# Sums of squares added up on VectorE first, GpSimd's squares later, adaLN units regrouped: one step of an eight-core hybrid encoder trunk

## The chip, the cores and the metric

The kernel runs as one program on the 8 cores of a Trainium2 chip. The cores don't talk to each other: each one computes 128 tokens of the prompt and one of the 8 sample streams, and recomputes what it needs of the tokens before its own. The metric is the device time of the slowest core in microseconds.

A core has TensorE (PE; PEld are its weight loads), VectorE (DVE), ScalarE (ACT), GpSimd (POOL) and SyncE (SP), which issues the transfers. Work on one engine goes in order; between engines the program waits on semaphores.

## What is computed

One layer with two sub-layers, each between RMS norms that are modulated by vectors computed from a condition c (adaLN):

```python
ada = cs @ w_ada + b_ada                       # cs = silu(c)
sh1, sc1, gt1, sh2, sc2, gt2 = split(ada, 6)
h = rmsnorm(x, g_pre_mix) * (1 + sc1) + sh1
m = token_mixer(h, ...)                        # HGRN2 recurrence and short conv, merged, then @ w_o
x = x + gt1 * rmsnorm(m, g_post_mix)
h = rmsnorm(x, g_pre_ffn) * (1 + sc2) + sh2
gate, val = split(h @ w_up)
ff = (silu(causal_dwconv(gate)) * val) @ w_down
x = x + gt2 * rmsnorm(ff, g_post_ffn)
```

The model has 1024 channels, the FFN 2816. All of it is float32. The states of the recurrence and of both convolutions are outputs too.

## The kernel before

Activations lie with channels on the 128 partitions and tokens along the free dimension: 148 tokens on a core (T: 16 of the sample, 4 of halo, 128 of its own), so x is 8 tiles (KD) of 148 columns. Weights come in units of 1 MB, one after another through a ring of 7 slots (the list LOADS, line 357 issues them on SP). Each load waits until PE has used up the unit that had its slot before (line 320).

PE's work is a list of numbered products (PRODUCTS). A product is two output tiles of 128 channels by 148 tokens, 16 matmuls with 8 tiles of input (lines 1369 and 1400; the trace shows each float32 matmul as two records). Products 4 to 21 are the input projection and the gates, 22 to 29 the projections of the two mixer branches (N_PB = 22, N_PA = 26), 30 to 33 the output projection w_o (N_O = 30), 34 to 55 the up projection (N_UP = 34; gate and value in turn), 56 to 67 the down projection (N_DOWN = 56; three units for each pair of output tiles). In each engine's program a table `steps[n]` says what else it does right after product n. That table, written out by hand, is what sets the order on an engine.

*The decays, behind product 15.* VectorE multiplies keys and queries by their decays (`decayed`, lines 990 and 992, 592 columns each); PE transposes the decayed keys (`kd_tokens`, line 1538) behind product 16. GpSimd squares x (`x_sq`, line 404, 1184 columns) and adds the 8 tiles up in three steps (line 406); it waits for the semaphore `taken`, which VectorE raises as the last step before `decayed`.

*The norms over channels.* The sum over 1024 channels of a square is a matmul with a matrix of ones for each tile (lines 1576, 1596, 1600, 1606), which also spreads the sum over all partitions. After product 30 + i, ScalarE squares the pair of tiles i (line 680, for the last pair line 687, behind the copies) and copies it, scaled by the gain, to M (`scaled_copy`, line 648). VectorE forms the products M·M and M·X of the pair (`pair_products`, lines 1061 and 1062) and adds the two tiles of each (lines 1065 and 1067). They are there so that the mean square of the new x can be had from sums of x², M·X and M² before the new x itself exists (`mean_square_x1`, lines 1088 to 1092). PE adds the squares pair by pair (`mixer_squares`) and the cross products (`cross_sums`) between the products:

```python
for i in range(3):
    steps[N_O + 1 + i] += [lambda i=i: mixer_squares(i)]
    steps[N_O + 1 + i] += [lambda i=i: cross_sums(i)] if i < 2 else []
    steps[N_DOWN + 3 * (i + 1)] += [lambda i=i: ffn_squares(i)]
steps[N_UP - 1] += [lambda: cross_sums(2), lambda: ada_of_section(20), lambda: mixer_squares(3),
                    lambda: cross_sums(3), lambda: ada_of_section(21), lambda: ada_of_section(22),
                    lambda: ada_of_section(23)]
```

`ada_of_section` is one weight unit of adaLN on PE (line 1224, 4 matmuls with 32 weight columns and 512 moving ones; the last four units, 20 to 23, are for the gain of the FFN).

*From the mixer to the FFN.* `between_layers` on ScalarE takes the root of both mean squares (lines 617 to 624) and modulates the 8 tiles of h2 (line 629); on VectorE it forms x1 (lines 1072, 1073) and its norm (`x1_norm`, line 1081) by pairs of tiles. PE opens the up projection with products 34 and 35 interleaved by input tile (`first_up_products`, line 1369). It needs both weight units before it starts, and h2 tile by tile.

*The end.* After each third down product ScalarE squares the pair (line 701) and copies it, scaled, to M; PE adds the squares (`ffn_squares`) behind the product after, the last pair behind product 67. Then ScalarE takes the root (`model_rstd(1)`), copies the last pair, and VectorE forms the output in two halves (lines 1198, 1199).

Of the kernel before, what the change touches and what calls it, by code (L numbers as in the profile page):

```python
# [14 lines left out]
P = 128  # L15
# [3 lines left out]
ALU = mybir.AluOpType  # L19
# [9 lines left out]
T = LS + HALO + OWN  # L29
# [3 lines left out]
LEVELS, SLEVELS, HLEVELS = 7, 4, 2  # L33
# [108 lines left out]
def build(nc, io):  # L142
# [20 lines left out]
    with top:  # L163
# [79 lines left out]
        pair_sums = sb(mix, "mm_xm_sums", [P, 3, 2, T])  # L243
        ms_x1 = sb(mix, "mean_square_x1", [P, 2, T])
        o_sq = KQ[:, 1].rearrange("p h t -> p (h t)")
# [8 lines left out]
        Y_out = sb(ffn, "y_out", [P, KD, T])  # L254
        ffn.close()
# [58 lines left out]
        with nc.Block() as block:  # L314
# [75 lines left out]
            def _(pool):  # L390
# [12 lines left out]
                pool.wait_ge(sem("taken"), LEVELS + 1)  # L403
# [8 lines left out]
            def _(act):  # L412
# [207 lines left out]
                def between_layers():  # L620
# [5 lines left out]
                    for k in range(KD):  # L626
                        act.wait_ge(sem("x1_norm"), k // 2 + 1)
# [34 lines left out]
                for n in range(4, len(PRODUCTS)):  # L662
# [35 lines left out]
                    elif n >= N_DOWN and (n - N_DOWN) % 3 == 2:  # L698
# [3 lines left out]
                        if p == 0:  # L702
                            act.wait_ge(sem("gain2"), 1)
                        if p == 3:
                            model_rstd(1)
                        scaled_copy(2 * p, pair(n)[:, 0], gain2)
                        scaled_copy(2 * p + 1, pair(n)[:, 1], gain2).then_inc(sem("ff"), 1)
# [4 lines left out]
            def _(dve):  # L712
# [323 lines left out]
                def between_layers():  # L1036
# [6 lines left out]
                    x1_norm(0)  # L1043
# [7 lines left out]
                def pair_products(i):  # L1051
# [11 lines left out]
                    if i < 3:  # L1063
                        dve.wait_ge(sem("pair_product"), 2 * i + 1)
                        dve.tensor_tensor(pair_sums[:, i, 0], mm[:, 0], mm[:, 1], ALU.add)
                        dve.wait_ge(sem("pair_product"), 2 * i + 2)
                        dve.tensor_tensor(pair_sums[:, i, 1], xm[:, 0], xm[:, 1], ALU.add).then_inc(sem("pair_summed"), 1)
# [7 lines left out]
                def x1_norm(i):  # L1075

                    ks = slice(2 * i, 2 * i + 2)
                    if i == 0:
                        dve.wait_ge(sem("post_rstd"), 2)
                    dve.wait_ge(sem("x1"), i + 1)  # L1080
                    dve.tensor_tensor(M[:, ks], X[:, ks], rstd[:, 1, :].unsqueeze(1).to_broadcast([P, 2, T]), ALU.mult) \
                        .then_inc(sem("x1_norm"), 1)

# [37 lines left out]
                for n in range(4, len(PRODUCTS)):  # L1121
# [69 lines left out]
                    for action in steps[n]:  # L1191
                        action()

# [8 lines left out]
            def _(pe):  # L1202
# [375 lines left out]
                def mixer_squares(i):  # L1578

                    if i < 3:  # L1580
                        pe.wait_ge(sem("m_sq"), i + 1)
                    else:
                        pe.wait_ge(sem(f"bank{(N_UP - 1) % 4}"), (N_UP - 1) // 4 + 1)
                    if i == 0:
                        pe.wait_ge(sem("o_rstd"), 1)
                    sum_squares(mix_sq, 2 * i)
                    last = sum_squares(mix_sq, 2 * i + 1)
                    if i == 3:
                        last.then_inc(sem("post_ms"), 1)

                def cross_sums(i):

                    if i == 0:
# [3 lines left out]
                    if i < 3:  # L1597
                        pe.wait_ge(sem("pair_summed"), i + 1)
                        for c in range(2):
                            pe.matmul(p5[:, (c + 1) * T:(c + 2) * T], ones, pair_sums[:, i, c], start=False, stop=False,  # L1600
                                      skip_group_check=True)
                    else:
                        for c, src in enumerate((mm, xm)):
                            pe.wait_ge(sem("pair_product"), 2 * i + c + 1)
# [5 lines left out]
                def ffn_squares(p):  # L1610

                    pe.wait_ge(sem("ff_sq"), p + 1)
                    if p == 0:
                        pe.wait_ge(sem("post_rstd"), 1)
                    sum_squares(ffn_sq, 2 * p)
                    last = sum_squares(ffn_sq, 2 * p + 1)
                    if p == 3:
                        last.then_inc(sem("post_ms"), 1)
# [13 lines left out]
                for i in range(3):  # L1632
                    steps[N_O + 1 + i] += [lambda i=i: mixer_squares(i)]
                    steps[N_O + 1 + i] += [lambda i=i: cross_sums(i)] if i < 2 else []
                    steps[N_DOWN + 3 * (i + 1)] += [lambda i=i: ffn_squares(i)]
# [132 lines left out]
```

## Time and profile before

| | us |
|---|---|
| three timed runs: median (lowest to highest) | 468.49 (443.64 to 514.24) |
| the profiled execution | 442.64 |
| its span on the slowest core (core 6), from first to last instruction | 440.8 |
| spans of the 8 cores | 438.6 to 440.8 |
| PE busy in the span | 414.9 (94%) |
| DVE, ACT, POOL busy | 194.2, 142.9, 8.2 |

Busy time is not the same as need: an engine that is busy beside the one that sets the end costs nothing. The chain that ended last follows the work back from the last instruction, at each step to what released it. The timeline lists instructions in order of time, like ones merged: start, duration, engine, line, operation, what it writes and reads, how many, and in brackets how long the engine stood idle before and what ended that. The tables by stretch give each engine's busy time there, then the granted TensorE clock as a share of full speed, the busy share of the DMA engines and the rate in GB/s.

### The profile page before, as it was taken

The numbers are of one execution on the slowest core, as the hardware profiler recorded it, in microseconds if no ns is written. First come the engines' busy times: TensorE is split into PE (matmuls) and PEld (weight loads), VectorE is DVE, ScalarE is ACT, GpSimd is POOL, SyncE is SP. The second block draws the span as 40 slices with busy tenths as digits, with TensorE's granted clock in tenths as the row PEclk, the third lists the DMA queues.
The fourth block names the chain that finished last, engine by engine and source line by source line (L and its number), as shares of the span: only waits on it lengthen the run. The fifth ranks groups of instructions, "written<-read, shape, count | busy, mean of one in ns | idle before, by whom it ended". The sixth has DMA issues, their size and how long they took to land.

```text
span 440.8 us, 7361 instructions; the slowest of 8 cores (438.6 to 440.8 us)
## 1 busy us (share of the span) xinstructions
PE 414.9 (94%) x3016; PEld 374.8 (85%) x3016; DVE 194.2 (44%) x439; ACT 142.9 (32%) x316; POOL 8.2 (2%) x15
## 2 busy tenths in 40 slices
PE   0699999999999999999999999989999999999992
PEld 0377887866878899999899888959999999999992
DVE  3445476998657725865621423254432422300002
ACT  2245456666343446124532401244010101101111
POOL 1000000000000010000500000000000000000000
PEclk9999999999999999999998999999999999999998
DMA  7998999541761056746643589999987677767101
GB/s 196 314 322 240 326 345 331 204 171 51 257 211 76 1 193 206 254 148 220 225 158 129 192 288 321 339 328 335 345 292 274 239 258 253 263 225 242 65 1 55
DMA packets 15874, 98.00 MB, mean 222 GB/s; under 512 B 2016, under 2 KB 2400, under 8 KB 5600
## 3 DMA queue, kind: packets, MB, share of 16 engines
q1 hardware_dynamic: 15840, 97.53, 65.6%
q8 instruction: 24, 0.39, 0.4%
q14 instruction: 10, 0.08, 0.1%
HBM read 96.34 MB, written 1.18 MB: 221 GB/s over the span
## 4 chain that ended last, share of the span: by engine, by line
PE 86%; DVE 6%; DMA 3%; ACT 2%; issue 1%; SPq 0%; DVEq 0%; ACTq 0%
PE p_products L1400 51%; PE p_products L1328 11%; PE p_products L1258 4%; DMA sb_raw_weights<-w_ada 3%; PE p L1237 2%; PE p_products L1369 2%; PE p L1211 2%; PE p_products L1316 2%; PE p L1316 1%; PE p L1353 1%; PE p L1576 1%; PE p L1516 1%; PE p L1224 1%; PE p L1247 1%; DVE sb_own_logf_steps L990 1%
## 5 line engine op out<-in xcount | busy, mean ns | idle before, releaser
L1400 PE MATMUL p_products<-sb_middle,sb_raw_weights 128*128 128x148 f32 x1216 | 159.1, 291 | 0.0
L1400 PEld LDWEIGHTS p_products<-sb_middle,sb_raw_weights 128*128 128x128 f32 x1216 | 156.3, 191 | 0.4
L1328 PE MATMUL p_products<-sb_weight_halves,sb_h_prefix_halves 128*128 128x512 f32 x288 | 69.0, 396 | 0.0
L1328 PEld LDWEIGHTS p_products<-sb_weight_halves,sb_h_prefix_halves 128*128 128x128 f32 x288 | 53.5, 188 | 14.3 <-issue 3.5
L1400 PE MATMUL p_products<-sb_hidden,sb_raw_weights 128*128 128x148 f32 x352 | 44.9, 289 | 0.0
L1400 PEld LDWEIGHTS p_products<-sb_hidden,sb_raw_weights 128*128 128x128 f32 x352 | 44.5, 190 | 0.0
L1198 DVE TENSOR_TENSOR sb_middle<-sb_middle,sb_rstd 128x592 f32<-128x592 f32 x2 | 1.5, 772 | 47.9 <-ACT sb_middle L648 47.9
L692 ACT ACTIVATE sb_gate_with_history<-p_products 128x296 f32<-128x296 f32 x11 | 4.6, 418 | 50.9 <-PE p_products L1400 47.7
L1169 DVE TENSOR_SCALAR sb_gate_with_history<-sb_gate_with_history,sb_constants 128x8 f32<-128x8 f32 x11 | 2.5, 231 | 41.3 <-ACT sb_gate_with_history L692 41.3
L1258 PE MATMUL p_products<-sb_middle,sb_raw_weights 128*128 128x149 f32 x128 | 20.2, 316 | 0.0
L1258 PEld LDWEIGHTS p_products<-sb_middle,sb_raw_weights 128*128 128x128 f32 x128 | 18.6, 208 | 0.1
L1400 PEld LDWEIGHTS p_products<-sb_merged,sb_raw_weights 128*128 128x128 f32 x128 | 16.3, 190 | 1.0 <-DVE sb_merged L1158 1.0
L1400 PE MATMUL p_products<-sb_merged,sb_raw_weights 128*128 128x148 f32 x128 | 16.9, 290 | 0.1
L522 ACT ACTIVATE sb_gate_softplus<-p_products 128x296 f32<-128x296 f32 x12 | 5.0, 415 | 35.0 <-PE p_products L1400 35.0
L522 ACT ACTIVATE sb_logf_steps<-sb_logf_steps 128x512 f32<-128x512 f32 x14 | 8.8, 632 | 20.9 <-DVE sb_logf_steps L872 16.7
L701 ACT ACTIVATE sb_ffn_squares<-p_products 128x296 f32<-128x296 f32 x4 | 1.7, 418 | 41.6 <-PE p_products L1400 41.6
L1177 DVE SCALAR_TENSOR_TENSOR sb_gate_conv<-sb_gate_with_history,sb_param_cols,sb_gate_conv 128x148 f32<-128x148 f32 x44 | 14.4, 370 | 0.8
L1127 DVE SCALAR_TENSOR_TENSOR sb_branch_gates<-p_products,sb_gate_softplus 128x296 f32<-128x296 f32 x8 | 3.7, 465 | 23.4 <-ACT sb_gate_softplus L524 23.4
L452 ACT ACTIVATE sb_middle<-sb_middle,sb_modulations 128x16 f32<-128x16 f32 (+1 forms) x16 | 6.3, 441 | 22.1 <-DVE sb_modulations L768 22.1
L749 DVE TENSOR_TENSOR sb_squares<-sb_squares 128x512 f32<-128x512 f32 (+5 forms) x24 | 11.7, 486 | 3.4 <-ACT sb_squares L424 2.8
L1237 PE MATMUL p<-sb_raw_weights,sb_silu_c 128*32 128x256 f32 x128 | 10.3, 447 | 2.9 <-DMA sb_raw_weights<-w_ada 2.9
L695 ACT ACTIVATE sb_gate_conv<-sb_gate_conv 128x296 f32<-128x296 f32 x11 | 4.9, 450 | 23.1 <-DVE sb_gate_conv L1177 23.1
(256 smaller groups left out, 510.2 us busy)
## 6 DMA issues: line engine op xcount, KB each, us to landing
sb_raw_weights<-w_main SPq DMA_DIRECT2D x48, 1024.0 KB, 6.2
sb_raw_weights<-w_ada SPq DMA_DIRECT2D x24, 1024.0 KB, 13.4
sb_raw_weights<-w_down SPq DMA_DIRECT2D x8, 1024.0 KB, 5.3
sb_raw_weights<-w_main SPq DMA_DIRECT2D x8, 512.0 KB, 14.1
sb_x_prefix<-x_prefix SPq DMA_DIRECT2D x7, 512.0 KB, 13.5
sb_raw_weights<-w_down SPq DMA_DIRECT2D x4, 768.0 KB, 4.2
sb_x_own<-x_own SPq DMA_DIRECT2D x1, 592.0 KB, 6.2
y<-sb_y_out SPq DMA_DIRECT2D x2, 296.0 KB, 2.3
```

Source lines behind the costliest of these rows:

```text
L452: last = act.activation(M[:, a, tokens], M[:, a, tokens], ACT.Identity, scale=scale1[:, a, c:c + 1], bias=shift1[:, a, c:c + 1])
L522: link(act.activation(t, z, ACT.Abs))
L695: act.activation(Y[:, i % 2], Y[:, i % 2], ACT.Silu).then_inc(sem("gate_silu"), 1)
L749: last = dve.tensor_tensor(sq[:, 0:half, 0:n], sq[:, 0:half, 0:n], sq[:, half:2 * half, 0:n], ALU.add)
L1177: last = dve.scalar_tensor_tensor(y[:, a], u, ffn_w[:, w, f:f + 1], y[:, a], ALU.mult, ALU.add)
L1211: last = pe.matmul(p6[COND * j:COND * (j + 1), :], silu_c[:, k, :], raw[:, n % RAW_SLOTS, j * 512:(j + 1) * 512], start=(k == 0), stop=(k ...
L1237: last = pe.matmul(p6[COND * j:COND * (j + 1), 0:2 * P], silu_c[:, k, :], raw[:, n % RAW_SLOTS, k * 2 * P:(k + 1) * 2 * P], start=(step == ...
L1258: last = pe.matmul(pz[:, m // 3, m % 3 * (T + 1):(m % 3 + 1) * (T + 1)], unit(a // 2)[:, at:at + P], M_bias[:, a, :], start=opens, stop=op ...
L1316: last = pe.matmul(bank, hp[:, 0, a, k, :], halves[:, k // 2, b, at:at + HW], start=(q == 0 and k == 0), stop=(q == 2 and k == KD - 1))
L1328: last = pe.matmul(zi(j) if part else zf(j), hp[:, j % 2, a, k, :], halves[:, k // 2, b, at:at + HW], start=(q == 0 and k == 0), stop=(q = ...
L1369: last = pe.matmul(pz[:, n % 4, i * T:(i + 1) * T], unit(PRODUCTS[n][0])[:, at:at + P], M[:, k, :], start=opens, stop=opens, skip_group_ch ...
L1400: last = pe.matmul(pz[:, bank, i * T:(i + 1) * T], unit(m)[:, at:at + P], moving[:, k0 + k, :], start=start, stop=stop, skip_group_check=n ...
```

## The change

Four edits. On PE, the squares of the first three pairs of the mixer's output, and of the FFN's, are no longer summed pair by pair: VectorE adds the six tiles up to one (`add_squares`, into mix_sum and ffn_sum), and PE takes one matmul for it (`first_pairs`) and two for the last pair (`last_pair_squares`). The sums of M·M and M·X of these three pairs are added up too (pair_sums), so that two matmuls take the place of six. All of these sums now stand behind product 33, ahead of all four adaLN units 20 to 23; the FFN's stand behind product 67. GpSimd waits for `decayed` instead of `taken`. The first norm of x1 goes tile by tile (`first_x1_norm`), and ScalarE's waits follow that. ScalarE copies the last FFN pair before it takes the root, not after.

```diff
-        pair_sums = sb(mix, "mm_xm_sums", [P, 3, 2, T])
+        pair_sums = sb(mix, "mm_xm_sums", [P, 2, 2, T])
+        mix_sum = sb(mix, "mixer_square_sum", [P, T])
...
+        ffn_sum = sb(ffn, "ffn_square_sum", [P, T])
...
-                pool.wait_ge(sem("taken"), LEVELS + 1)
+                pool.wait_ge(sem("decayed"), 2)
                 link(pool.tensor_tensor(x_sq[:, :, :], X[:, :, :], X[:, :, :], ALU.mult))
...
                     for k in range(KD):
-                        act.wait_ge(sem("x1_norm"), k // 2 + 1)
+                        act.wait_ge(sem("x1_norm"), k + 1 if k < 2 else k // 2 + 2)
...
+                        scaled_copy(2 * p, pair(n)[:, 0], gain2)
+                        scaled_copy(2 * p + 1, pair(n)[:, 1], gain2).then_inc(sem("ff"), 1)
                         if p == 3:
                             model_rstd(1)
-                        scaled_copy(2 * p, pair(n)[:, 0], gain2)
-                        scaled_copy(2 * p + 1, pair(n)[:, 1], gain2).then_inc(sem("ff"), 1)
...
                     if i < 3:
+                        sums = pair_sums[:, 1 if i else 0]
                         dve.wait_ge(sem("pair_product"), 2 * i + 1)
-                        dve.tensor_tensor(pair_sums[:, i, 0], mm[:, 0], mm[:, 1], ALU.add)
+                        dve.tensor_tensor(sums[:, 0], mm[:, 0], mm[:, 1], ALU.add).then_inc(sem("pair_added"), 1)
                         dve.wait_ge(sem("pair_product"), 2 * i + 2)
-                        dve.tensor_tensor(pair_sums[:, i, 1], xm[:, 0], xm[:, 1], ALU.add).then_inc(sem("pair_summed"), 1)
+                        dve.tensor_tensor(sums[:, 1], xm[:, 0], xm[:, 1], ALU.add).then_inc(sem("pair_added"), 1)
+                        dve.wait_ge(sem("pair_added"), 2 * i + 2)
+                        if i:
+                            dve.tensor_tensor(pair_sums[:, 0], pair_sums[:, 0], sums, ALU.add).then_inc(sem("pair_summed"), 1)
+                            dve.wait_ge(sem("pair_summed"), i + 1)
+                        else:
+                            dve.sem_inc(sem("pair_summed"), 1)
+                        add_squares(mix_sum, mix_sq, i, "m_sq", "mixer_summed")
+
+                def add_squares(total, squares, i, squared, summed):
+                    dve.wait_ge(sem(squared), i + 1)
+                    a, b = squares[:, 2 * i], squares[:, 2 * i + 1]
+                    if i == 0:
+                        dve.tensor_tensor(total[:, :], a, b, ALU.add).then_inc(sem(summed), 1)
+                    else:
+                        link(dve.tensor_tensor(a, a, b, ALU.add))
+                        dve.wait_ge(sem(summed), i)
+                        dve.tensor_tensor(total[:, :], total[:, :], a, ALU.add).then_inc(sem(summed), 1)
...
+                def first_x1_norm():
+                    dve.wait_ge(sem("post_rstd"), 2)
+                    dve.wait_ge(sem("x1"), 1)
+                    for k in range(2):
+                        dve.tensor_tensor(M[:, k], X[:, k], rstd[:, 1, :], ALU.mult).then_inc(sem("x1_norm"), 1)
...
+                for p in range(3):
+                    add_squares(ffn_sum, ffn_sq, p, "ff_sq", "ffn_summed")
...
+                def first_pairs(total):
+                    pe.matmul(p4[:, 0:T], ones, total, start=True, stop=False)
+
+                def last_pair_squares(pairs):
+                    for k in range(2):
+                        last = pe.matmul(p4[:, 0:T], ones, pairs[:, 6 + k], start=False, stop=k == 1)
+                    last.then_inc(sem("post_ms"), 1)
+
+                def mixer_squares(last_pair):
+                    if not last_pair:
+                        pe.wait_ge(sem("o_rstd"), 1)
+                        pe.wait_ge(sem("mixer_summed"), 3)
+                        first_pairs(mix_sum[:, :])
+                    else:
                         pe.wait_ge(sem(f"bank{(N_UP - 1) % 4}"), (N_UP - 1) // 4 + 1)
+                        last_pair_squares(mix_sq)
...
+                        pe.wait_ge(sem("pair_summed"), 3)
                         for c in range(2):
-                            pe.matmul(p5[:, (c + 1) * T:(c + 2) * T], ones, pair_sums[:, i, c], start=False, stop=False,
+                            pe.matmul(p5[:, (c + 1) * T:(c + 2) * T], ones, pair_sums[:, 0, c], start=False, stop=False,
...
+                def ffn_squares():
+                    pe.wait_ge(sem("post_rstd"), 1)
+                    pe.wait_ge(sem("ffn_summed"), 3)
+                    first_pairs(ffn_sum[:, :])
+                    pe.wait_ge(sem("ff_sq"), 4)
+                    last_pair_squares(ffn_sq)
...
-                for i in range(3):
-                    steps[N_O + 1 + i] += [lambda i=i: mixer_squares(i)]
-                    steps[N_O + 1 + i] += [lambda i=i: cross_sums(i)] if i < 2 else []
-                    steps[N_DOWN + 3 * (i + 1)] += [lambda i=i: ffn_squares(i)]
...
-                steps[N_UP - 1] += [lambda: cross_sums(2), lambda: ada_of_section(20), lambda: mixer_squares(3),
-                                    lambda: cross_sums(3), lambda: ada_of_section(21), lambda: ada_of_section(22),
-                                    lambda: ada_of_section(23)]
+                steps[N_UP - 1] += [lambda: cross_sums(False), lambda: mixer_squares(False), lambda: mixer_squares(True),
+                                    lambda: cross_sums(True), lambda: ada_of_section(20), lambda: ada_of_section(21),
+                                    lambda: ada_of_section(22), lambda: ada_of_section(23)]
...
-                steps[len(PRODUCTS) - 1] += [lambda: ffn_squares(3)]
+                steps[len(PRODUCTS) - 1] += [ffn_squares]
```

## Rows read from the trace of the kernel before

**Rows 1.** The chain that ended last, by engine, whole span.

```profile
PE 86%; DVE 6%; DMA 3%; ACT 2%; issue 1%; SPq 0%; DVEq 0%; ACTq 0%
```

**Rows 2.** Timeline, 213 to 219.5 us: GpSimd, VectorE, and PE behind them.

```profile
213.45 2.16 POOL L404 TENSOR_TENSOR sb_x_squares<-sb_x_own 128x1184 f32<-128x1184 f32 x1 [50.99 <-DVEq L986]
213.46 2.78 DVE L990 TENSOR_TENSOR sb_own_logf_steps<-sb_k,sb_decay_to_end 128x592 f32<-128x592 f32 x1
...
215.69 3.76 POOL L406 TENSOR_TENSOR sb_x_squares<-sb_x_squares 128x592 f32<-128x592 f32 x3
...
216.30 0.66 PE L1538 MATMUL p<-sb_constants,sb_own_logf_steps 128*128 128x128 f32 x4 [0.76 <-DVE sb_own_logf_steps L990]
...
218.12 0.45 DVE L1127 SCALAR_TENSOR_TENSOR sb_branch_gates<-p_products,sb_gate_softplus 128x296 f32<-128x296 f32 x1
```

**Rows 3.** Timeline, the tail behind product 67.

```profile
431.93 0.42 ACT L701 ACTIVATE sb_ffn_squares<-p_products 128x296 f32<-128x296 f32 x1 [10.30 <-PE p_products L1400]
...
432.40 0.77 PE L1576 MATMUL p<-sb_ffn_squares,sb_constants 128*128 128x148 f32 x4 [0.51 <-ACT sb_ffn_squares L701]
...
433.62 0.33 ACT L618 ACTIVATE sb_rstd<-sb_rstd 128x148 f32<-128x148 f32 x1
433.85 0.94 ACT L648 ACTIVATE sb_middle<-p_products,sb_modulations 128x16 f32<-128x16 f32 x4
434.90 0.78 DVE L1198 TENSOR_TENSOR sb_middle<-sb_middle,sb_rstd 128x592 f32<-128x592 f32 x1 [47.88 <-ACT sb_middle L648]
```

**Rows 4.** The chain piece by piece: start us, us, what, from 277 us on.

```profile
277.45 0.50 PE p L1576 x4
...
278.71 4.03 PE p_products L1400 x32
...
287.77 0.50 PE p L1576 x4
...
288.78 1.00 PE p L1224 x8
...
290.47 1.02 PE p L1606 x8
...
424.34 0.50 PE p L1576 x4
```

**Rows 5.** Timeline, 285 to 296 us: VectorE, ScalarE and the first up product.

```profile
285.06 0.31 DVE L1067 TENSOR_TENSOR sb_mm_xm_sums<-sb_xm_products 128x148 f32<-128x148 f32 x1
...
288.64 0.43 ACT L687 ACTIVATE sb_branch_gates<-p_products 128x296 f32<-128x296 f32 x1
...
294.22 0.47 DVE L1081 TENSOR_TENSOR sb_middle<-sb_x_own,sb_rstd 128x296 f32<-128x296 f32 x1
...
295.72 4.52 PE L1369 MATMUL p_products<-sb_middle,sb_raw_weights 128*128 128x148 f32 x34 [1.52 <-ACT sb_middle L629]
```

**Rows 6.** By stretch: us, PE, PEld, DVE, ACT, POOL busy, clock, DMA, GB/s.

```profile
253.00:293.00 40.00, 39.94 (x316) 34.71 (x318) 11.73 (x32) 5.80 (x22) 0.00 (x0) 1.00 0.95 317
```

**Rows 7.** Issues on SP, core 6 and then core 5: the second up unit.

```profile
282.83 0.34 SPq L357 DMA_DIRECT2D sb_raw_weights<-w_main  x1
...
282.15 11.81 SPq L357 DMA_DIRECT2D sb_raw_weights<-w_main  x6
```

**Rows 8.** That one issue, us to landing (last column): core 6, then core 5.

```profile
sb_raw_weights<-w_main SPq DMA_DIRECT2D x1, 1024.0 KB, 10.2
...
sb_raw_weights<-w_main SPq DMA_DIRECT2D x1, 1024.0 KB, 11.3
```

**Rows 9.** Timeline of PE on core 5: the first up product.

```profile
295.04 2.13 PE L1369 MATMUL p_products<-sb_middle,sb_raw_weights 128*128 128x148 f32 x15 [1.52 <-ACT sb_middle L629]
```

**Rows 10.** Spans and mean granted clocks of the cores: core 5.

```profile
core 5: 439.9 us, clock 0.991
```

**Rows 11.** By stretch, columns as in rows 6: core 6, core 1.

```profile
231.80:235.20 3.40, 3.40 (x16) 3.40 (x15) 0.67 (x3) 0.00 (x0) 0.00 (x0) 0.50 0.16 65
...
231.80:235.20 3.40, 3.40 (x29) 3.40 (x28) 1.18 (x5) 0.00 (x0) 0.00 (x0) 1.00 0.31 128
```

More of the change, by code:

```diff
@@ L1042, in between_layers @@
                     x1_piece(0)
-                    x1_norm(0)
+                    first_x1_norm()
                     x1_piece(1)
@@ L1077, in x1_norm @@
                     ks = slice(2 * i, 2 * i + 2)
-                    if i == 0:
-                        dve.wait_ge(sem("post_rstd"), 2)
                     dve.wait_ge(sem("x1"), i + 1)
@@ L1576, in sum_squares, with cross_sums @@
                     return pe.matmul(p4[:, 0:T], ones, src[:, k, :], start=(k == 0), stop=(k == KD - 1))
-                def mixer_squares(i):
-                    if i < 3:
-                        pe.wait_ge(sem("m_sq"), i + 1)
+                def first_pairs(total):
[9 more added lines that the diff above has]
+                        first_pairs(mix_sum[:, :])
                     else:
                         pe.wait_ge(sem(f"bank{(N_UP - 1) % 4}"), (N_UP - 1) // 4 + 1)
[L1584 to L1593, printed above, removed]
+                        last_pair_squares(mix_sq)
+                def cross_sums(last_pair):
+                    if not last_pair:
                         pe.wait_ge(sem("x_sq"), 1)
@@ L1596, in cross_sums @@
                         pe.matmul(p5[:, 0:T], ones, x_sq[:, 0], start=True, stop=True)
-                    if i < 3:
-                        pe.wait_ge(sem("pair_summed"), i + 1)
+                        pe.wait_ge(sem("pair_summed"), 3)
                         for c in range(2):
-                            pe.matmul(p5[:, (c + 1) * T:(c + 2) * T], ones, pair_sums[:, i, c], start=False, stop=False,
+                            pe.matmul(p5[:, (c + 1) * T:(c + 2) * T], ones, pair_sums[:, 0, c], start=False, stop=False,
                                       skip_group_check=True)
@@ L1603, in cross_sums @@
                         for c, src in enumerate((mm, xm)):
-                            pe.wait_ge(sem("pair_product"), 2 * i + c + 1)
+                            pe.wait_ge(sem("pair_product"), 7 + c)
                             for k in range(2):
@@ L1608, in cross_sums @@
                         last.then_inc(sem("cross_ms"), 1)
[L1610 to L1618, printed above, removed]
+                def ffn_squares():
[4 more added lines that the diff above has]
+                    last_pair_squares(ffn_sq)
                 steps = {n: [] for n in range(len(PRODUCTS))}
```

## Prediction

> **What bounds the kernel now.** I read the profile from the outside in: first the chain that ended last, then the waits of TensorE (PE), then the timeline around each edited place, then the transfers. The chain runs for 86% of the span over PE [rows 1]. So an instruction taken off PE's queue in a full stretch is worth its own time, and one taken off VectorE or ScalarE is worth only what PE waited for it. The change touches four places, and each has its own limit.
>
> First, the decay products, at 213 us. VectorE's product for the decayed keys (line 990) takes 2.78 us for 592 columns; the same operation of the same width takes 0.78 us at the end of the kernel [rows 2, 3]. It starts together with GpSimd's squares of x (line 404, 2.16 us) and ends 0.63 us after them. PE waits 0.76 us for it before line 1538. I read this as VectorE held up by GpSimd.
>
> Second, the output projection, products 30 to 33, 268 to 288 us. PE is full, and between the products it does sums of squares and cross sums: two matmuls with the matrix of ones are 0.50 us on the chain [rows 4], so one is 0.25 us.
>
> Third, the turn from the mixer to the FFN, 288 to 296 us. A serial chain (scaled copies, squares, sums, mean square, rstd, x1, h2) sets the end; PE fills it with adaLN units and at last idles 1.52 us [rows 4, 5].
>
> Fourth, the down projection to the end. PE is full to 431.9 us, with the same 0.50 us sums of squares between products, and then there is a serial tail over ScalarE and VectorE [rows 3, 4].
>
> A fifth thing bounds nothing yet: from 253 to 293 us the DMA engines are 0.95 busy at 317 GB/s [rows 6], and the second of the two units that PE needs to open the up projection is issued at 282.83 us and takes 10.2 us [rows 7, 8].
>
> **The change part by part.** Numbers are of core 6, the slowest, unless said otherwise.
>
> *GpSimd behind the decay products.* Line 990 falls from 2.78 to about 0.78 us and ends near 214.25 us, ahead of the end of PE's product 16 (216.30 minus the wait of 0.76, 215.54 us). PE's wait goes but for some 0.06 us: gain 0.70 us. The bounds are 0, if GpSimd isn't the cause, and 0.76. GpSimd then starts near 215.0 us and works about 5.9 us, 2.16 and 3.76 [rows 2]. Nothing is queued behind it on its engine, and its result is read some 60 us later. In that time VectorE has one operation, line 1127, which reads one operand from PSUM; at 218.12 us it ran beside GpSimd's adds in 0.45 us [rows 2]. I cost the move itself at nothing.
>
> *Between the output products.* After product 31, PE did 2 squares, 1 sum of x and 2 cross sums (1.26 us, the step from 277.45 to 278.71), after product 32 another 4 (1.00 us). Both go: 2.26 us. After product 33, 2 squares and 2 cross sums become x's sum, 2 cross sums and 1 square sum, 4 matmuls for 4; these now lie in the time in which PE would wait for ScalarE anyway (next edit). VectorE pays: for pairs 1 and 2 three more operations (0.47, 0.31 and 0.31 us by the rows of the same widths [rows 5]), about 1.2 us with their waits, for pair 0 one. Its work on pair 2 ended at 285.37 us [rows 5], 2.6 us after product 32 (278.71 and 4.03 [rows 4]); with the additions 3.9 us after it. PE asks for that sum 0.75 us after product 33, or 4.8 us after product 32. So PE's new wait for the sums is covered by 0.9 us; behind it on PE stand the last pair's sums, the adaLN units and the first up product, and each us by which VectorE is later than that costs one. The bounds for this part are 0 and 2.26; I take 2.26, since PE's own rows carry it.
>
> *Order behind product 33.* Its end is 287.77 us on the chain. ScalarE's last square ends at 289.07 us [rows 5], but PE comes to it only when adaLN unit 20 is done, at 289.78 us (288.78 and 1.00) [rows 4]. In the new order PE has 4 matmuls (1.00 us) and then waits to 1.30 us after the product, plus 0.07 us, a little over the 0.05 between the last square and its matmuls in the tail [rows 3]. So the last sums start 0.64 us earlier against product 33: bounds 0 and 0.71, taken 0.64. All four adaLN units follow the cross sums, which ended 3.72 us after the product (290.47 and 1.02) and will end 3.08 after it: at 1.00 us each the units end at 7.08. PE started on h2 7.95 us after the product and could at 7.15 (next edit): the cover is 0.07 us, so 0 lost, and a tenth or two if a unit needs a little more. Product 33 will end at 287.77 - 0.70 - 2.26 = 284.81 us, so unit 20 ends at 288.9 instead of 289.78 and the other three by more earlier: SyncE's loads that wait for these units go out earlier too.
>
> *First norm split by tile.* ScalarE starts on half a tile pair: 0.47 us becomes 0.31 [rows 5], 0.16 us; the bounds are 0 and 0.16.
>
> *FFN.* The three pairs of sums between the down products go, 3 times 0.50 us, 1.50 us [rows 4]. VectorE has nothing else there, so the presums cost nothing. At the end ScalarE does the scaled copies (0.94 us) while PE sums the last squares (432.40 to 433.17) instead of after rstd. The exponential still ends near 433.95, and the last VectorE stretch starts about 0.1 us later instead of at 434.90: 0.85 us [rows 3]; bounds 0 and 0.94.
>
> The sum is 0.70 + 2.26 + 0.64 + 0.16 + 1.50 + 0.85 = 6.11 us.
>
> *What is late next.* PE comes to the up projection 3.06 us earlier in relation to the loads (all but the first term, which moves PE and its releases alike). The queue is full from 253 us on, so I let the second unit land only 0.70 us earlier. On core 6 that is 282.83 + 10.2 - 0.70 = 292.33 us against PE at 295.72 - 3.76 = 291.96: a wait of 0.37 us. On core 5 it is 282.15 + 11.3 - 0.70 = 292.75 against 295.04 - 3.76 = 291.28: 1.47 us [rows 7 to 9]. Core 6 ends at 440.8 - 6.11 + 0.37 = 435.1, core 5 at 439.9 - 6.11 + 1.47 = 435.3 us [rows 10]; the slowest is 435.3.
>
> The Trainium skill, HBM Reference, Specifications (TRN2), gives each of two cores of a pair that stream at once about 358 GB/s. Were the 12.7 MB of that stretch moved at this rate instead of at the 317 GB/s of the row, the unit would land some 4.6 us earlier and no core would wait for it: at the skill's rate core 6 would be last at 434.7. The trace's rate is the lower one, and it decides.
>
> The profiled execution took 442.64 us, 1.81 us more than its span; 435.3 + 1.81 = 437.1 us, 1.3% faster. The median of the three runs shown is 468.49 us, of 443.64 to 514.24. The profiled one lies beside the lowest of them, and no row explains the other two, so I forecast for executions like the profiled one.
>
> **Rivals.**
> *A, no wait for weights*: the unit lands as PE comes earlier. For it: on core 6 only 0.37 us is missing. Against it: 0.95 busy DMA engines. Then core 6 is last: 440.8 - 6.11 + 1.81 = 436.5 us.
> *B, the unit lands no earlier at all*: PE on core 5 waits to 293.45, 2.17 us, and it ends at 436.0, with 437.8 us in all. For it: the queue is filled long before. Against it: its first loads follow PE's releases, which move by 0.70 us.
> *C, the granted clock falls in the turn and stays low.* Four units with 32 weight columns in a row and a wait for weights stand where PE had a mixture. For it: at 231.8 us, right behind a stretch of narrow readout matmuls, the granted clock is 0.50 (1.2 GHz) for 3.40 us on core 6, and PE ends 16 matmuls where core 1, at 1.00 (2.4 GHz), ends 29 [rows 11]: 13 times 0.126 us, 1.64 us. Against it: before the change three such units and 1.52 us of idle time passed at 1.00. The gain of 5.5 us is gone after 3.4 such stretches; with four in a row the time is 437.1 + 6.6 = 443.7 us, slower than before.
> *D, the drop at 231.8 us goes*, as on core 1, because the readout comes 0.70 us earlier: 437.1 - 1.64 = 435.5 us. It would have to go on all slow cores at once.
> *E, GpSimd isn't what slows line 990*, and the wait stays: 437.8 us.
>
> **How the numbers follow.** The forecast has a chance of 0.55, A 0.14, B 0.12, C 0.04, D 0.09, E 0.06. The range goes down to A and D together (434.9) less most of the 1.0 us between the profiled run and the lowest one shown: 434.0. Upward, the first, third and last terms at their lower bounds give 439.3; with the same 1.0 and one drop of the clock more (1.64) 441.9: 442.0. About 2% is what a measurement of this kernel tells from no change, and that is 433.8 and 451.5 us. Below the first lie only A and D together with one more drop of the clock gone: 0.09. Above the second lies only a long form of C or something that I don't see: 0.04. Within 2%: 0.87.
>
> **What would show it.** In the trace after, line 990 near 0.78 us and no wait in front of line 1538; output products back to back, about 4.1 us from one to the next; the last square's matmuls 1.4 us behind product 33; adaLN units without a gap up to the first up product, and in front of that product a wait for weights on some cores; down products without sums between; the last VectorE stretch 2.1 us, not 3.0, behind product 67. Wrong would be: PE waiting for VectorE's sums, a wait in front of the first up product of over 3 us, or a granted clock of 0.50 in the turn.

## The result and the profile after

The change takes 439.22 us (median of 7 runs), the kernel before 443.59 us (median of 7): a ratio of 0.9898, 95% interval 0.9885 to 0.9911, or 4.5 us (3.9 to 5.1). Both medians and all ratios below are over more runs than the three shown ahead; ratios leave disturbed runs out, which is why 468.49 us plays no part. The forecast was 437.1 us, a ratio of 0.9875 to the 442.64 us of the profiled execution; as the kernel before takes 443.59 us here, the time is off by 2.1 us and the gain by 1.0 (5.5 against 4.5). The span of the change in its profile is 436.7 us on the slowest core, core 3; I had put 435.3.

The spans of the cores (us, mean granted clock):

```profile
core 3: 436.7 us, clock 0.992
core 4: 435.9 us, clock 0.993
...
core 6: 431.3 us, clock 0.996
...
die 0 (median of its cores): 434.9 us, clock 0.992
die 1 (median of its cores): 435.1 us, clock 0.994
```

The spread is new: 431.3 to 436.7 us, where it was 438.6 to 440.8. Cores 3 and 4 belong to what went otherwise; core 6, the slowest before, is now the fastest.

The timeline at the decay products, core 3 (line numbers are two higher than before):

```profile
213.60 0.78 DVE L992 TENSOR_TENSOR sb_own_logf_steps<-sb_k,sb_decay_to_end 128x592 f32<-128x592 f32 x1
...
215.15 2.16 POOL L406 TENSOR_TENSOR sb_x_squares<-sb_x_own 128x1184 f32<-128x1184 f32 x1 [52.54 <-DVE sb_own_logf_steps L994]
...
215.52 0.60 PE L1567 MATMUL p<-sb_constants,sb_own_logf_steps 128*128 128x128 f32 x4
...
217.13 0.47 DVE L1153 SCALAR_TENSOR_TENSOR sb_branch_gates<-p_products,sb_gate_softplus 128x296 f32<-128x296 f32 x1 [2.07 <-ACT sb_gate_softplus L526]
...
217.38 2.92 POOL L408 TENSOR_TENSOR sb_x_squares<-sb_x_squares 128x592 f32<-128x592 f32 x3
```

This answers to [rows 2]. Line 992, which was 990, takes 0.78 us instead of 2.78, and PE's line 1567 (1538 before) has no idle time in front of it. GpSimd starts behind both products, and VectorE's gate operation at 217.13 us runs in 0.47 us beside it. The first term, 0.70 us, came as it was put.

The timeline from the output projection to the up projection, core 3:

```profile
270.68 12.33 PE L1429 MATMUL p_products<-sb_merged,sb_raw_weights 128*128 128x148 f32 x96
...
282.49 0.31 DVE L1088 TENSOR_TENSOR sb_mixer_square_sum<-sb_mixer_square_sum,sb_branch_gates 128x148 f32<-128x148 f32 x1
...
282.85 0.41 PE L1632 MATMUL p<-sb_x_squares,sb_constants 128*128 128x148 f32 x2
...
283.88 0.43 ACT L689 ACTIVATE sb_branch_gates<-p_products 128x296 f32<-128x296 f32 x1
...
284.37 0.77 PE L1614 MATMUL p<-sb_branch_gates,sb_constants 128*128 128x148 f32 x4 [0.35 <-ACT sb_branch_gates L689]
...
286.07 3.64 PE L1253 MATMUL p<-sb_raw_weights,sb_silu_c 128*32 128x512 f32 x32
...
289.30 5.77 ACT L631 ACTIVATE sb_middle<-sb_middle,sb_modulations 128x16 f32<-128x16 f32 x16 [0.58 <-DVE sb_middle L1108]
...
292.53 9.72 PE L1398 MATMUL p_products<-sb_middle,sb_raw_weights 128*128 128x148 f32 x62 [2.81 <-ACT sb_middle L631]
```

Read against [rows 4, 5]. Products 31 to 33 are one stretch of 96 matmuls in 12.33 us with no sums between. VectorE's sum of squares is done at 282.80 us, just ahead of 282.85, when PE begins the sums with x's; it asks for that one at 283.60. ScalarE's square ends at 284.31 and PE takes it at 284.37, 1.52 us behind the start of the sums. Before, on core 6, the distance was 2.09 us, with adaLN unit 20 in it:

```profile
287.61 0.67 PE L1576 MATMUL p<-sb_branch_gates,sb_constants 128*128 128x148 f32 x4
...
289.70 0.77 PE L1576 MATMUL p<-sb_branch_gates,sb_constants 128*128 128x148 f32 x4
```

In the change the four adaLN units end at 289.71. So far this is the forecast.

Then PE stands still for 2.81 us. The row names ScalarE's line 631 as the releaser, but that line starts at 289.30 and does 16 pieces in 5.77 us, so the two pieces of the first tile were done near 290.0. PE waits for two weight units and h2 there. The second unit's load went out at 279.08 us, and for that issue the DMA view has, as its last column, the us to landing:

```profile
sb_raw_weights<-w_main SPq DMA_DIRECT2D x1, 1024.0 KB, 13.2
```

279.08 + 13.2 is 292.3 us, and PE starts at 292.53. The wait is one for weights; the releaser named had long been done.

The table by stretch of core 3 (PE, PEld, DVE, ACT, POOL busy, then clock, DMA share, GB/s):

```profile
289.70:292.50 2.80, 0.01 (x2) 0.01 (x1) 2.66 (x7) 2.73 (x8) 0.00 (x0) 1.00 0.98 293
...
293.25:296.66 3.41, 3.41 (x17) 3.41 (x16) 0.31 (x1) 1.81 (x6) 0.00 (x0) 0.50 0.99 296
296.70:300.00 3.30, 3.30 (x28) 3.30 (x28) 0.00 (x0) 0.00 (x0) 0.00 (x0) 1.00 0.92 283
```

PE is idle in the first stretch, while the DMA engines are 0.98 busy. Shortly after its start on the up projection the granted clock goes to 0.50 (1.2 GHz) for 3.41 us: 17 matmul records there, 28 in the 3.30 us behind it. Core 4, which stood still for 2.62 us, shows the same stretch at 0.50; the other six, at 0.65 to 2.35 us, don't.

The tail, core 3, against [rows 3]:

```profile
428.71 0.41 PE L1609 MATMUL p<-sb_ffn_square_sum,sb_constants 128*128 128x148 f32 x2
428.91 0.42 ACT L703 ACTIVATE sb_ffn_squares<-p_products 128x296 f32<-128x296 f32 x1 [9.80 <-PE p_products L1429]
...
429.38 0.77 PE L1614 MATMUL p<-sb_ffn_squares,sb_constants 128*128 128x148 f32 x4 [0.26 <-ACT sb_ffn_squares L703]
...
430.60 0.33 ACT L620 ACTIVATE sb_rstd<-sb_rstd 128x148 f32<-128x148 f32 x1
430.96 0.78 DVE L1227 TENSOR_TENSOR sb_middle<-sb_middle,sb_rstd 128x592 f32<-128x592 f32 x1 [12.02 <-ACT sb_rstd L620]
```

The last VectorE stretch starts 2.05 us behind the start of the last square, where [rows 3] have 2.97: 0.92 us for the 0.85 that I had put.

### The profile page after: what moved, and what is told of

Read it like the earlier page. It is cut to its first block, busy times and chain, and to the rows that moved or that the text cites. A ratio compares the mean times of both kernels' runs of the same rounds, so it can differ in the third digit from the quotient of the medians.

```text
span 436.7 us, 7325 instructions; the slowest of 8 cores (431.3 to 436.7 us)
## 1 busy us (share of the span) xinstructions
PE 410.9 (94%) x2988; PEld 371.3 (85%) x2988; DVE 195.2 (45%) x452; ACT 143.0 (33%) x316; POOL 7.8 (2%) x15
## 4 chain that ended last, share of the span: by engine, by line
PE 86%; DVE 6%; DMA 3%; ACT 2%; issue 1%; SPq 0%; DVEq 0%
PE p_products L1429 52%; PE p_products L1357 11%; PE p_products L1287 4%; DMA sb_raw_weights<-w_ada 3%; PE p_products L1398 2%; PE p L1266 2%; PE p L1240 2%; PE p_products L1345 2%; PE p L1345 1%; PE p L1382 1%; PE p L1545 1%; PE p L1276 1%; PE p L1253 1%; PE p L1577 1%; DVE sb_squares L751 1%
## 5 line engine op out<-in xcount | busy, mean ns | idle before, releaser
L1429 PE MATMUL p_products<-sb_middle,sb_raw_weights 128*128 128x148 f32 x1216 | 157.4, 289 | 0.0
L1429 PEld LDWEIGHTS p_products<-sb_middle,sb_raw_weights 128*128 128x128 f32 x1216 | 154.6, 189 | 0.4
L1287 PEld LDWEIGHTS p_products<-sb_middle,sb_raw_weights 128*128 128x128 f32 x128 | 18.6, 208 | 0.1
L1398 PEld LDWEIGHTS p_products<-sb_middle,sb_raw_weights 128*128 128x128 f32 x64 | 9.8, 221 | 3.7 <-issue 3.7
L1398 PE MATMUL p_products<-sb_middle,sb_raw_weights 128*128 128x148 f32 x64 | 10.0, 325 | 2.8 <-ACT sb_middle L631 2.8
```

What stands on the lines that cost most here:

```text
L1287: last = pe.matmul(pz[:, m // 3, m % 3 * (T + 1):(m % 3 + 1) * (T + 1)], unit(a // 2)[:, at:at + P], M_bias[:, a, :], start=opens, stop=op ...
L1398: last = pe.matmul(pz[:, n % 4, i * T:(i + 1) * T], unit(PRODUCTS[n][0])[:, at:at + P], M[:, k, :], start=opens, stop=opens, skip_group_ch ...
L1429: last = pe.matmul(pz[:, bank, i * T:(i + 1) * T], unit(m)[:, at:at + P], moving[:, k0 + k, :], start=start, stop=stop, skip_group_check=n ...
```

## The experiments

Two theories about the missing gain were on record: W, that PE now reaches the up projection before its second weight unit, and L, that PE waits for h2 and the terms were too large.

**The change again.** No edit.

> The change itself once more, beside the next three on one chip. Two theories stand. W: PE now reaches the up projection before its second weight unit has landed; the wait gives back 1.5 to 2.5 us of the 6.1, and on the cores that wait longest the granted clock falls behind it for one stretch (1.64 us). L: the last profile's wait is what its row names, ScalarE's h2, and some of the six terms are smaller than I put them. Both: ratio 0.988 to 0.991. W: the second unit lands 0.1 to 0.3 us ahead of the first up product on most cores, and no other core than those with the longest waits has a granted clock of 0.50 there.

Ratio 0.9893 (0.9862 to 0.9924). Again two cores, 3 and 4, have a stretch of 0.50 in the turn, behind 3.22 and 2.00 us of standing still, and core 3 is the slowest, at 437.3 us. The idle time alone doesn't settle where the clock falls: core 0 stood for 2.06 us here and kept 1.00, and core 4, with 2.00, did not. That part of W missed. That PE waits for the unit held: in both executions, on all eight cores, PE starts the up projection 0.2 to 0.3 us behind the landing of the second unit.

**State writes later.** The three outputs of the mixer's states went out right behind the load of the first up unit, ahead of the second; here they go ten units later.

```diff
-                    if LOADS[n] == ("main", U_UP):
+                    if LOADS[n] == ("main", U_UP + 10):
                         hold("new_states", 2)
```

> The change, with the three state writes (0.52 MB) issued ten weight units later, so that they no longer stand ahead of the second up unit in the full queue. W: that unit lands about 1.6 us earlier, the wait shrinks to 1 us or less, the granted clock stays at 1.00 in the turn, and the time falls by 1.5 to 3 us against the change: ratio 0.983 to 0.987. L: the loads are not what PE waits for, so nothing moves: 0.988 to 0.991.

Ratio 0.9848 (0.9829 to 0.9867), 6.7 us under the kernel before. In its slowest core, core 6, the timeline and the us to landing of the issue at 280.32 are:

```profile
280.32 11.09 SPq L359 DMA_DIRECT2D sb_raw_weights<-w_main  x6
...
284.09 0.41 PE L1632 MATMUL p<-sb_x_squares,sb_constants 128*128 128x148 f32 x2
...
285.62 0.77 PE L1614 MATMUL p<-sb_branch_gates,sb_constants 128*128 128x148 f32 x4 [0.35 <-ACT sb_branch_gates L689]
...
287.33 3.64 PE L1253 MATMUL p<-sb_raw_weights,sb_silu_c 128*32 128x512 f32 x32
...
291.48 1.75 PE L1398 MATMUL p_products<-sb_middle,sb_raw_weights 128*128 128x148 f32 x12 [0.51 <-ACT sb_middle L631]
```

```profile
sb_raw_weights<-w_main SPq DMA_DIRECT2D x1, 1024.0 KB, 9.9
```

The unit lands at 290.2 us, 9.9 us after its issue, and PE starts at 291.48, 0.51 us behind the end of the adaLN units: now the chain to h2 is what PE waits for, 0.51 or 0.52 us on all eight cores. So of the 2.81 us in the change some 2.3 are the unit's. No core has a granted clock of 0.50 in the turn. L falls. This is also the version that beats both kernels: 435.69 us in the profiled execution.

**The same edit on the kernel before.**

> The kernel before with the same move of the state writes, as a control. W: there the second up unit landed 1.2 to 4.1 us ahead of the first up product on every core, so nothing is won: ratio 0.999 to 1.001. If the writes cost something of their own, wherever they stand ahead of loads, it falls here too, by up to 1.6 us (0.996).

Ratio 1.0009 (0.9991 to 1.0028). The writes cost nothing as long as PE comes later than the unit.

**The mixer's part undone**, run twice. The lines of PE's table and of `pair_products` are those of the kernel before; all else is the change.

```diff
-                steps[N_UP - 1] += [lambda: cross_sums(False), lambda: mixer_squares(False), lambda: mixer_squares(True),
-                                    lambda: cross_sums(True), lambda: ada_of_section(20), lambda: ada_of_section(21),
-                                    lambda: ada_of_section(22), lambda: ada_of_section(23)]
+                for i in range(3):
+                    steps[N_O + 1 + i] += [lambda i=i: mixer_squares(i)]
+                    steps[N_O + 1 + i] += [lambda i=i: cross_sums(i)] if i < 2 else []
+                steps[N_UP - 1] += [lambda: cross_sums(2), lambda: ada_of_section(20), lambda: mixer_squares(3),
+                                    lambda: cross_sums(3), lambda: ada_of_section(21), lambda: ada_of_section(22),
+                                    lambda: ada_of_section(23)]
```

> The change with the mixer's part undone: squares and cross sums pair by pair between the output products and adaLN unit 20 in its old place; GpSimd's squares behind the decay products, the norm by tile and the whole FFN part stay. By the terms these bring 0.70 + 0.16 + 1.50 + 0.85 = 3.2 us: ratio 0.9925 to 0.9935, and the wait for the second up unit is under 0.5 us. W: so the mixer's part, 2.90 us on PE, is worth only 1 to 1.5 us in the change. L: the time is above 0.995, as these terms are the smaller ones, and the mixer's part brings most of the change.

> The change with the mixer's part undone, a second time, as the first left one run to go by (438.76 us). W: 0.990 to 0.993, so that the mixer's part (2.90 us of PE's path) brings under 1.5 us in the change. L: 0.995 or more.

The first left a single run of 438.76 us and no interval. The second has a ratio of 0.9900 (0.9885 to 0.9915). Without the mixer's part the kernel is as fast as with it: 2.90 us off PE's path were worth 0.1 to 0.3 us, less than the intervals. The single run of the first, 438.76 us, also lies among those of the change beside it, 436.48 to 439.07. The spans of the second run, its slowest core and the medians of cores 0 to 3 and 4 to 7:

```profile
core 2: 437.4 us, clock 0.994
...
die 0 (median of its cores): 436.4 us, clock 0.995
die 1 (median of its cores): 435.6 us, clock 0.995
```

In the profile of the change the medians are 434.9 and 435.1, 1.5 and 0.5 us less, and the slowest core is 0.7 us faster. The mixer's part does shorten the middle core; the wait, and the clock behind it, take most of it back on the core that counts. The other parts brought 4.4 us (3.8 to 5.1), more than the 3.2 us of their terms, and the ratio lies below the 0.9925 to 0.9935 that I had expected of them; what the rest is I take up below.

**The mixer's part undone, state writes late.**

> The same with the late state writes. W: with the mixer's sums in the old places PE comes to the up projection behind its second unit, so the late writes bring nothing: the same ratio as the run beside it, within 0.002; against the change with the late state writes (0.9848) it is 2.5 to 3.1 us slower, 0.9905 to 0.992, which is what the mixer's part is worth once no load is in its way. L: it is no slower than the change with the late writes.

Ratio 0.9902 (0.9884 to 0.992). Against 0.9848 that is 2.4 us, give or take 1.2 by the two intervals: the mixer's part, once no load stands in its way, where the terms said 2.90.

**The wait filled.** Eight matmuls of constants behind the last adaLN unit; their results are not used.

```diff
+                def filler():
+                    pe.wait_ge(sem("post_rstd"), 1)
+                    for _ in range(8):
+                        pe.matmul(p4[:, 0:T], ones, const[:, 0:T], start=True, stop=True)
...
-                                    lambda: ada_of_section(22), lambda: ada_of_section(23)]
+                                    lambda: ada_of_section(22), lambda: ada_of_section(23), filler]
```

> The change with 8 matmuls of constants behind adaLN unit 23 (128 by 148 like a product, 2.0 us, results unused), so that PE is busy for most of the time in which it waits for the second up unit; the loads stay as in the change. If the wait on PE is what makes the granted clock fall in the turn, it stays at 1.00 there on all eight cores, and the slowest cores end up to 1.64 us earlier, while cores that waited less than 2 us lose what is left: ratio 0.986 to 0.990. If the fall comes from something else (the drop at 230 us comes back a second time, or the narrow adaLN matmuls themselves), some cores show 0.50 there as before and the slowest core stays at 436.7 us or more.

Ratio 0.9881 (0.9864 to 0.9899). No core has 0.50 in the turn. On its slowest core, core 0, the timeline of PE and the table by stretch:

```profile
290.36 2.28 PE L1649 MATMUL p<-sb_constants 128*128 128x148 f32 x16
...
293.21 2.00 PE L1398 MATMUL p_products<-sb_middle,sb_raw_weights 128*128 128x148 f32 x14 [0.57 <-ACT sb_middle L631]
```

```profile
290.00:293.20 3.20, 2.64 (x21) 2.08 (x17) 3.06 (x8) 3.12 (x9) 0.00 (x0) 1.00 1.01 307
293.20:296.60 3.40, 3.39 (x27) 3.40 (x28) 1.01 (x3) 2.58 (x8) 0.00 (x0) 1.00 0.95 296
```

PE still waits 0.57 us for the unit behind the filler, and keeps 1.00 after it. With the idle stretch filled no core's clock fell (0 of 8, against 4 of the 16 core profiles of the change). That points to the standing still, but eight cores are too few to show it, as chance could spare them all. The time is not measurably better than the change's either, since the wait for the weights itself stays.

**GpSimd's squares back beside the decay products**, with the late state writes.

```diff
-                pool.wait_ge(sem("decayed"), 2)
+                pool.wait_ge(sem("taken"), LEVELS + 1)
```

> The change with the late state writes, and GpSimd's squares of x back beside VectorE's decay products. If GpSimd is what slows them, line 992 takes 2.8 us again instead of 0.78, PE waits 0.76 us for it, and as nothing gives the time back now, the ratio is 0.0016 above that of the late state writes alone: 0.986 to 0.987. If the loads still limit the turn, it is the same: 0.9848.

Ratio 0.9865 (0.9843 to 0.9887), 0.0017 or 0.75 us above the late writes alone; the intervals overlap, but the timeline shows the whole of it:

```profile
213.84 2.16 POOL L406 TENSOR_TENSOR sb_x_squares<-sb_x_own 128x1184 f32<-128x1184 f32 x1 [50.99 <-DVEq L988]
213.85 2.78 DVE L992 TENSOR_TENSOR sb_own_logf_steps<-sb_k,sb_decay_to_end 128x592 f32<-128x592 f32 x1
...
216.69 0.66 PE L1567 MATMUL p<-sb_constants,sb_own_logf_steps 128*128 128x128 f32 x4 [0.76 <-DVE sb_own_logf_steps L992]
```

VectorE's line 992 is back at 2.78 us and PE's wait at 0.76. GpSimd is the cause. The Trainium skill, SBUF — State Buffer, section SBUF: two separate sides, has GpSimd and a VectorE operation with two SBUF inputs exclude each other for a whole instruction. The trace agrees: line 992 ends 0.63 us after GpSimd's squares do, and the gate operation, which reads one operand from PSUM, ran beside GpSimd's adds without loss.

**Unit 20 ahead of the last squares**, with the late state writes: `ada_of_section(20)` stands between `mixer_squares(False)` and `mixer_squares(True)`.

> The change with the late state writes, and adaLN unit 20 ahead of the last pair's squares. By the step on the order, the squares then start 2.0 to 2.1 us behind product 33 instead of 1.5, so h2 and the first up product are 0.5 to 0.6 us later against product 33; the ratio is about 0.001 higher, less than the interval. If the chain to h2 doesn't hang on those sums, the distance stays.

Ratio 0.9859 (0.983 to 0.9887), within the interval of the late writes. PE's timeline, core 2:

```profile
284.19 0.41 PE L1632 MATMUL p<-sb_x_squares,sb_constants 128*128 128x148 f32 x2
...
285.29 1.07 PE L1253 MATMUL p<-sb_raw_weights,sb_silu_c 128*32 128x512 f32 x8
286.28 0.77 PE L1614 MATMUL p<-sb_branch_gates,sb_constants 128*128 128x148 f32 x4
...
292.14 1.12 PE L1398 MATMUL p_products<-sb_middle,sb_raw_weights 128*128 128x148 f32 x7 [1.37 <-ACT sb_middle L631]
```

From x's sum to the last squares it is 2.09 us, where the late writes have 1.53 (284.09 to 285.62), and to the first up product 7.95 instead of 7.39: 0.56 us each. I had put 0.64 for this step.

**The FFN part alone**, on the kernel before: `add_squares` for the FFN, one `ffn_squares` behind product 67, and the scaled copies ahead of the root.

> The kernel before with the FFN part of the change alone: squares of three pairs added up by VectorE, one sum and the last pair's two behind product 67, scaled copies ahead of the root. Nothing there waits for loads, so the terms hold in full, 1.50 and 0.85 us: ratio 0.994 to 0.9955, and the last VectorE stretch starts 2.1 us behind product 67 instead of 3.0. If the sums between the down products were hidden, only the tail's 0.85 is won: 0.998.

Ratio 0.9951 (0.9919 to 0.9982), 2.2 us (0.8 to 3.6) for terms of 2.35. The tail on core 3:

```profile
431.19 0.42 ACT L702 ACTIVATE sb_ffn_squares<-p_products 128x296 f32<-128x296 f32 x1 [9.80 <-PE p_products L1415]
...
433.25 0.77 DVE L1213 TENSOR_TENSOR sb_middle<-sb_middle,sb_rstd 128x592 f32<-128x592 f32 x1 [12.02 <-ACT sb_rstd L619]
```

2.06 us from the last square to the last VectorE stretch, as in the change.

## Why the prediction came out as it did

The direction held, and the time lies in the range and within 2%; the gain was 1.0 us, a quarter, too large, and one step carries that: the price of the wait for weights. Two of the signs of being wrong that I had named came: a granted clock of 0.50 in the turn, and in the second execution a wait in front of the first up product of over 3 us (3.22, core 3).

The terms can be read on each core apart from the spread of the slowest one: from the start of line 1538 (1567 in the change) to the core's last instruction, which is its span less that start (core 6 before: 440.8 - 216.30 = 224.5). The two columns are cores without and with the stretch at 0.50 near 230 us of [rows 11].

| us from that line to the end | without | with |
|---|---|---|
| the kernel before | 222.7 | 224.2 to 224.5 |
| FFN part alone, cores 0 to 5 | 220.2 | 221.9 to 222.1 |
| mixer's part undone, all three runs | 219.9 to 220.3 | 221.6 to 221.9 |
| the change, state writes late | 217.1 to 217.3 | 218.8 to 219.0 |
| the change, both runs, 1.00 in the turn | 217.1 to 218.5 | 219.1 to 220.6 |
| the change, both runs, 0.50 in the turn | 220.3 to 221.2 | 223.2 |

*GpSimd:* right in place and size, 0.76 us of wait and 0.75 us between the runs.

*Between the output products, order, norm:* right on PE's path. The sums went, the output products take 4.1 us each, VectorE kept up, and the order is worth 0.56 us instead of 0.64. With the loads out of the way the mixer's part is 2.8 to 2.9 us in the means of these cores, for 2.90 (2.26 and 0.64).

*FFN:* right, 2.2 us of 2.35 between the runs and 2.4 to 2.5 in these means, the tail's 0.85 being 0.92.

So the terms stand. The five that lie behind line 1538 sum to 5.41 us, and from the kernel before to the change with late state writes the means fall by 5.4 to 5.5.

*What is late next:* this step failed in its size, and in taking one execution's distances for the cores' own. I let the second up unit cost 1.47 us, which was its figure on core 5, the later of the two cores that I had set out. As core 5 ended 0.9 us ahead of core 6, that took only 0.6 us off the gain of 6.11; in the runs it is 2.2 us, from the 6.7 of the late state writes to 4.5. On core 3 the unit cost 2.3 us and the clock behind it 1.67, 4.0 together. From rows of core 3 of the kernel before, the same sum would have been:

```profile
214.39 0.66 PE L1538 MATMUL p<-sb_constants,sb_own_logf_steps 128*128 128x128 f32 x4 [0.76 <-DVE sb_own_logf_steps L990]
...
293.81 3.39 PE L1369 MATMUL p_products<-sb_middle,sb_raw_weights 128*128 128x148 f32 x25 [1.52 <-ACT sb_middle L629]
```

```profile
280.93 11.81 SPq L357 DMA_DIRECT2D sb_raw_weights<-w_main  x6
```

```profile
sb_raw_weights<-w_main SPq DMA_DIRECT2D x1, 1024.0 KB, 10.5
```

The unit landed at 280.93 + 10.5 = 291.4 us, so 290.73 against PE at 293.81 - 3.76 = 290.05: 0.7 us to wait. In the change it was 2.3 us there, and 2.7 in its second execution, with core 5 at 1.3 and 0.0. Core 3 waits longest in both profiles, but in the five runs behind the ratio the slowest core is 3, 6, 2, 6 and 5. The largest of eight waits decides, not the one read from one profile.

The landing moved with PE's releases, as I had let it. On core 3 it lies 77.0 us behind line 1538 before (214.39 to 291.4) and 76.8 behind 1567 after (215.52 to 292.3). Over the cores it is 76.0 before without the stretch near 230 us and 75.3 to 78.2 with it, and in both executions of the change 74.5 to 76.8 without and 76.5 to 78.9 with. So a core's unit can come some 2 us sooner or later for the same place of PE. Core 3 had the stretch before and not in the profile of the change, so its PE came 1.64 us earlier while its landing did not, which with the 0.7 makes the 2.3; in the second execution it had the stretch, and its unit came latest of all, at 78.9. What makes a core's unit late stays open.

*Rival C* came in a short form: one stretch of 3.41 us at 0.50 on two cores, not four in a row. I had given it only the long form. On a core that has it, the first two up products take 9.97 us instead of 8.30. *Rival D*: in the profile of the change the drop near 230 us stands on three cores only. Without it core 6 ends first, at 431.3 us, but cores 3 and 4 are without it too, and there the wait and the clock took more than it gave. *Rival A* is what the late state writes make true: 6.7 us (5.9 to 7.6), where the six terms sum to 6.11. *Rival B* isn't borne out, as the landing follows PE, but the spread over the cores is wider than the 0.70 us in question. *Rival E* falls with the early squares.

The Trainium skill, HBM Reference, Specifications (TRN2), has about 358 GB/s for each core of a streaming pair. The trace stays under it here too: 293 GB/s at a DMA share of 0.98 while core 3 waits.

*What stays open:* the parts other than the mixer's bring 4.4 us (3.8 to 5.1), and with late state writes the whole brings 6.7, where these means and PE's wait at line 1538 give 2.6 + 0.76 = 3.4 and 5.4 + 0.76 = 6.2. The drop of the clock near 230 us is rarer when GpSimd's squares come later: it stands in 22 of 30 core profiles with them beside the decay products (eight each of the kernel before, the same with late writes, and the early squares, six of the FFN part alone) and in 26 of 64 with them behind (the other eight profiles). At 1.64 us each that is 0.5 us in the mean over the cores, an estimate, and would close half of the gap or all of it. I had not forecast it; it is luck, and it hides part of what the wait cost. But the slowest core often still has the drop, and no run here shows what makes it rarer.

## What to carry to other kernels

When work is taken off the engine that sets the end, look up when the next transfer it needs lands, on every core and in more than one execution: here the queue capped the gain from there on, and what PE saved ahead of it only lengthened the wait. What stands in a full queue ahead of such a transfer and is needed by nobody yet (here 0.52 MB of results) is then worth moving: 2.2 us here, the clock behind the wait included, while the same edit on the slower kernel was worth nothing. A wait's named releaser has to be held against its own end time before it is believed. And where the slowest of several cores is the measure, the distance from one common instruction to the end, core by core, shows the size of a term that the slowest core's time hides.

## What the runs showed of the hardware

The granted clock fell to 0.50 for 3.41 us behind 2.00 to 3.22 us of standing still that followed 3.64 us of adaLN units with 32 weight columns, on 4 of 16 core profiles of the change. On others it kept 1.00 behind up to 2.35 us, and on all eight cores once the wait was filled with ordinary matmuls. One such stretch takes 1.67 us from PE: 64 matmul records take 9.97 us on the cores that have it and 8.30 on cores that don't.

VectorE's 592-column product took 0.78 us alone and 2.78 us when GpSimd's 2.16 us product began 0.01 us earlier, so that a GpSimd instruction that nobody waited for yet cost PE 0.76 us, some 60 us before its result was read. GpSimd's three additions took 3.76 us beside VectorE's second product and 2.92 us without it.
